# A transformer block in fp32: the third branch's attention scores as two fp32r passes over split operands

### Which function is being tuned?

```python
def dsa_attention(q, k, v, q_idx, k_idx, w_idx, bias_tab, q_g, k_g):
    q = rms_norm(q, q_g) * (HEAD_DIM ** -0.5)
    k = rms_norm(k, k_g)
    ...
        _, sel = lax.top_k(score, top_k)
        k_sel = gather(k, sel)
        v_sel = gather(v, sel)
        bias = bias_tab[t5_bucket(sel - q_pos[None, :, None])]
        ok = (sel // CHUNK) <= q_chunk[None, :, None]
        s = jnp.einsum('bqhd,bqkd->bqhk', qb, k_sel).astype(jnp.float32)
        s = s + jnp.swapaxes(bias, -1, -2).astype(jnp.float32)
        s = jnp.where(ok[:, :, None, :], s, NEG)
        p = jax.nn.softmax(s, axis=-1)
        return jnp.einsum('bqhk,bqkd->bqhd', p.astype(v.dtype), v_sel)
```

### What does the change do?

In branch C the keys are split once per layer into a high part `ck_hi` (fp32r, the rounded keys) and a low part `ck_lo` (the rest), both on the two row halves alike. Three slots ahead of a job, ScalarE writes the high part of each of its two query heads on the head's row half and VectorE the low part on the other half (`query_hi`, `query_lo`). The scores of a head are then two fp32r matmuls of 128 rows into the same bank, one with `ck_lo` and one with `ck_hi`. The buffers lie in space that is free at that time (`ikT` after the index scores, an unused quarter of `work`, `ytmp`). A and B are unchanged.

```diff
--- before.py
+++ after.py
@@ -133,6 +133,7 @@
 N_JOBS = (A_HEADS + (B_HEADS + C_HEADS) // 2) * TT
 JOBS = [Job(g) for g in range(N_JOBS)]
 A_JOBS = A_HEADS * TT
+C_FIRST = A_JOBS + B_HEADS // 2 * TT
 SLOTS = N_JOBS + 3
 ROWS_SCALED, ROWS_TURNED = 4, 5
 
@@ -276,12 +277,17 @@
         xn = mixed[:, :, :].rearrange("p (t a) n -> p t (a n)", a=2)
         chunk_rows = (ptmp[:, :, :], mixed[:, 0:TT, :])
 
+        ytmp_low = low_twin("ytmp_low", [P, SEQ], F32R)
         ytmp = sb("ytmp", [P, SEQ])
         oT_hi = sb("oT_hi", [P, 4, SEQ], F32R)
         oT_lo = sb("oT_lo", [P, 4, SEQ], F32R)
         o_rows = sb("o_rows", [P, 2, TT, P])
         probs = sb("probs", [P, 4, SEQ])
         pT = sb("pT", [P, 2, SEQ])
+        ck_hi, ck_lo = ikT[:, :], work_low[:, 5, 2]
+
+        cq_parts = [work_low[:, 5, 3, 0:2 * P], work_low[:, 5, 3, 2 * P:4 * P], ytmp_low[:, 0:2 * P],
+                    ytmp_low[:, 2 * P:4 * P]]
         held = [aqT, akT]
         gates = [[gT[:, dt, :] for dt in range(KT)], [mixed[:, dt, :] for dt in range(KT)],
                  [av[:, dt, :] for dt in range(4)] + [bqT[:, dt, :] for dt in range(4)]]
@@ -490,7 +496,8 @@
         chunk_normed = sem("chunk_normed")
         t_done = sem("t_done")
         t_free = sem("t_free")
-        idx_hi = sem("idx_hi")
+        high_parts = sem("high_parts")
+        c_split = sem("c_split")
         idx_done = sem("idx_done")
         relu_done = sem("relu_done")
         relu_used = sem("relu_used")
@@ -511,7 +518,6 @@
         y2_hi = sem("y2_hi")
         x_back = sem("x_back")
         dve = [sem(f"dve_{l}") for l in range(DEPTH)]
-        wrhi_done = sem("wrhi_done")
         wr_split = sem("wr_split")
         logits_done = sem("logits_done")
         parts_copied = sem("parts_copied")
@@ -561,8 +567,8 @@
         early_sems = [par, row_par, gain_in, x_gained, gain_spread, gain_ready, hi_by_left, *raw_in, split_hi, split_done, unit_used, par_turned, pcol_ready,
                       lam_summed, lam_exped, gains_ready, ss_act, ss_dve, ms_done, rs_done, xn_done, nt_done,
                       nhi_done, nlo_done, g_done, g_free, chunk_copied, squared, reduced, cms_done, crs_done,
-                      chunk_normed, t_done, t_free, idx_hi, idx_done, relu_done, relu_used, s_done, soft_done, exp_done,
-                      p_ready, pv_done, o_free, oms_done, ors_done, o_scaled, ohi_done, *bias_in, x_back, wrhi_done,
+                      chunk_normed, t_done, t_free, high_parts, c_split, idx_done, relu_done, relu_used, s_done, soft_done, exp_done,
+                      p_ready, pv_done, o_free, oms_done, ors_done, o_scaled, ohi_done, *bias_in, x_back,
                       wr_split, logits_done, parts_copied, logits_summed, xn_out, picked, counted, onehot_ready,
                       slots_in, slots_counted, slots_known, halves_known, first_hot, stair_in, *pair_in,
                       pair_set, y2_sum, y2_hi]
@@ -1187,7 +1193,14 @@
                     pe.wait_ge(soft_done, g)
                 q, k = {"A": (aqT, akT[:, job.u, :]), "C": (cqT, ckT),
                         "B": (bqT, bkT[:, 2 * job.u // (B_HEADS // B_KV), :])}[job.name]
+                if job.name == "C":
+                    pe.wait_ge(c_split, g - C_FIRST + 2)
                 for m in range(2):
+                    if job.name == "C":
+                        parts = cq_parts[job.i][:, m * P:(m + 1) * P]
+                        nc.tensor.matmul(S[m][:, cols], parts, ck_lo[:, keys], start=True, stop=False)
+                        last = nc.tensor.matmul(S[m][:, cols], parts, ck_hi[:, keys], start=False, stop=True)
+                        continue
                     r = slice(HD * m, HD * (m + 1))
                     last = nc.tensor.matmul(S[m][:, cols], q[r, job.u, job.i * P:(job.i + 1) * P], k[r, keys],
                                             start=True, stop=True)
@@ -1595,7 +1608,7 @@
                     k_gain = {"A": 1, "B": 3, "C": 5}
                     if name == "I" and b:
                         dst, src = (ikT[:, :], src) if b == 1 else (iqT[:, b - 2, :], src[:, 0:SEQ - P])
-                        nc.scalar.activation(dst, src, ACT.Copy).then_inc(idx_hi, 1)
+                        nc.scalar.activation(dst, src, ACT.Copy).then_inc(high_parts, 1)
                         fills[0] += 1
                         continue
                     if name == "I":
@@ -1637,6 +1650,16 @@
                                          ACT.Copy).then_inc(t_free, 1)
                     return
                 nc.scalar.activation(pT_bufs[job.g % 2][:, m, 0:job.nk], T[0][:, 0:job.nk], ACT.Copy).then_inc(t_free, 1)
+
+            def query_hi(job):
+
+                if job.i + C_FIRST < job.g:
+                    act.wait_ge(s_done, SCORED[job.g - TT])
+                for m in range(2):
+                    r = slice(HD * m, HD * (m + 1))
+                    last = nc.scalar.activation(cq_parts[job.i][r, m * P:(m + 1) * P],
+                                                cqT[r, job.u, job.i * P:(job.i + 1) * P], ACT.Copy)
+                last.then_inc(high_parts, 1)
 
             def pair_hi(q, src):
                 act.wait_ge(g_done, 4 * (dense_chunk("y", q // 4, 1) + 1))
@@ -1657,6 +1680,8 @@
                         exps(job_at(s - 1))
                     if turning and turning.turns == 2:
                         copy_turned(turning, 1)
+                    if job_at(s + 3) and job_at(s + 3).name == "C":
+                        query_hi(job_at(s + 3))
                     ended = job_at(s - 3)
                     if ended and ended.pair is not None and ended.i == TT - 1:
                         act.wait_ge(pv_done, valued(ended.g))
@@ -1785,6 +1810,8 @@
                         chunk_roots(c)
                     for n in range(4, 12 if c == 1 else 4):
                         index_relu(n)
+                    if c == 1:
+                        nc.scalar.activation(ck_hi, ckT, ACT.Copy).then_inc(high_parts, 1)
                 attention()
 
                 act.wait_ge(g_free, 4 * OUT_CHUNK)
@@ -1969,7 +1996,7 @@
 
             def index_lo(b):
 
-                v.wait_ge(idx_hi, b)
+                v.wait_ge(high_parts, b)
                 bank = turn_banks[b % 4]
                 parts = (slice(32, 64), slice(96, 128)) if b == 1 else (slice(64, 128),)
                 for r in parts:
@@ -2123,7 +2150,20 @@
                 nc.vector.scalar_tensor_tensor(hT_lo[:, dt, :], G[dt % 4][:, :], 0.5, hT_hi[:, dt, :].bitcast(F32),
                                                ALU.mult, ALU.subtract).then_inc(g_free, 1)
 
+            def query_lo(job):
+
+                v.wait_ge(high_parts, T_BLOCKS["I"] + job.g - C_FIRST + 1)
+                for m in range(2):
+                    r, other = slice(HD * m, HD * (m + 1)), slice(HD * (1 - m), HD * (2 - m))
+                    cols = slice(m * P, (m + 1) * P)
+                    last = nc.vector.tensor_tensor(cq_parts[job.i][other, cols],
+                                                   cqT[r, job.u, job.i * P:(job.i + 1) * P],
+                                                   cq_parts[job.i][r, cols].bitcast(F32), ALU.subtract)
+                last.then_inc(c_split, 1)
+
             def attention():
+                v.wait_ge(high_parts, T_BLOCKS["I"])
+                nc.vector.tensor_tensor(ck_lo, ckT, ck_hi.bitcast(F32), ALU.subtract).then_inc(c_split, 1)
                 for s in range(SLOTS):
                     for q, slot in SPLIT_SLOT.items():
                         if slot == s:
@@ -2132,6 +2172,8 @@
                         soft(job_at(s))
                     if job_at(s - 1) and s != SCALED_BETWEEN:
                         post(job_at(s - 1))
+                    if job_at(s + 3) and job_at(s + 3).name == "C":
+                        query_lo(job_at(s + 3))
                     ended = job_at(s - 3)
                     if ended and ended.name == "A":
                         if ended.g % 2:
```

### What did one profiled run look like?

How to read it: one execution, slowest core, us unless ns; L and a number is a source line. 1 busy time by engine, 2 the same in 40 slices (tenths; PEclk the granted TensorE clock), 3 DMA queues, 4 the chain that set the end, 5 groups by cost and what they waited for, 6 DMA issues and landing times.

```text
span 1375.7 us, 19997 instructions
## 1 busy us (share of the span) xinstructions
PE 1341.9 (98%) x6992; PEld 1054.8 (77%) x6992; DVE 929.7 (68%) x2019; ACT 598.7 (44%) x1250; POOL 789.9 (57%) x599
## 2 busy tenths in 40 slices
PE   7999999999999999999789999999999999999997
PEld 5888877777777877778578887777777778777784
DVE  4598866646684357999447887666467741599992
ACT  4433333343433145777444332433434421477771
POOL 4666645444345665768656575554444457557783
PEclk9999999999999999999899999999999999999999
DMA  5436422223221579999633242222322128699994
GB/s 156 132 104 172 123 84 75 72 69 106 85 68 62 197 280 343 366 372 364 152 114 93 61 123 92 75 69 74 86 87 91 62 77 290 233 379 367 360 333 106
DMA packets 115065, 225.34 MB, mean 164 GB/s; under 512 B 18666, under 2 KB 28324, under 8 KB 114958
## 3 DMA queue, kind: packets, MB, share of 16 engines
q1 hardware_dynamic: 102526, 198.64, 42.9%
q0 software_dynamic: 9936, 16.81, 5.3%
q10 hardware_dynamic: 2496, 8.52, 1.6%
HBM read 216.52 MB, written 31.25 MB: 180 GB/s over the span
## 4 chain that ended last, share of the span: by engine, by line
PE 86%; DVE 8%; ACT 2%; POOL 1%; issue 1%; DMA 1%; POOLq 0%; SPq 0%; ACTq 0%; DVEq 0%
PE bank L996 22%; PE bank L998 21%; PE bank L997 21%; PE bank L1192 4%; PE bank L1313 3%; PE bank L1204 3%; PE bank L1225 3%; PE bank L1273 2%; PE bank L1215 1%; PE bank L1146 1%; POOL w_lo L847 1%; DVE score L1995 1%; DVE probs L2065 1%; DVE mixed L1956 1%; DVE mixed L1872 1%
## 5 line engine op out<-in xcount | busy, mean ns | idle before, releaser
L841 POOL TENSOR_SCALAR w_hi<-raw 128x1024 fp32r<-128x1024 f32 (+2 forms) x142 | 148.7, 1047 | 402.6 <-PE bank L998 400.0
L847 POOL TENSOR_TENSOR w_lo<-raw,w_hi 128x512 fp32r<-128x512 f32 (+2 forms) x288 | 361.9, 1277 | 16.4 <-ACT w_hi L1776 4.6
L997 PE MATMUL bank<-w_hi,hT_lo 128*128 128x512 f32 (+2 forms) x696 | 258.5, 371 | 0.0
L996 PE MATMUL bank<-w_lo,hT_hi 128*128 128x512 f32 (+2 forms) x576 | 215.6, 374 | 2.5 <-DVE hT_lo L1880 1.0
L998 PE MATMUL bank<-w_hi,hT_hi 128*128 128x512 f32 (+2 forms) x576 | 211.6, 367 | 0.0
L996 PE MATMUL bank<-hT_lo,w_hi 128*128 128x512 f32 x384 | 159.4, 415 | 0.0
L998 PE MATMUL bank<-hT_hi,w_hi 128*128 128x512 f32 x384 | 150.7, 392 | 0.0
L997 PE MATMUL bank<-hT_hi,w_lo 128*128 128x512 f32 x384 | 150.2, 391 | 0.0
L997 PEld LDWEIGHTS bank<-w_hi,hT_lo 128*128 128x128 f32 x696 | 131.3, 189 | 20.3
L996 PEld LDWEIGHTS bank<-w_lo,hT_hi 128*128 128x128 f32 x576 | 108.5, 188 | 23.1 <-issue 1.9
L998 PEld LDWEIGHTS bank<-w_hi,hT_hi 128*128 128x128 f32 x576 | 108.3, 188 | 17.8
(11 more groups left out here) (367 smaller groups left out, 2917.4 us busy)
## 6 DMA issues: line engine op xcount, KB each, us to landing
raw<-in_w_gate SPq DMA_DIRECT2D x48, 512.0 KB, 3.9
work<-in_w_ff_gate SPq DMA_DIRECT2D x46, 512.0 KB, 6.4
work<-in_w_ff_up SPq DMA_DIRECT2D x46, 512.0 KB, 9.0
work<-in_w_ff_down SPq DMA_DIRECT2D x23, 1024.0 KB, 9.7
raw<-in_w_in SPq DMA_DIRECT2D x40, 512.0 KB, 3.7
raw<-in_w_branch SPq DMA_DIRECT2D x24, 512.0 KB, 3.6
w_lo_raw<-in_w_ff_down SPq DMA_DIRECT2D x10, 1024.0 KB, 8.9
X<-in_w_ff_gate SPq DMA_DIRECT2D x20, 512.0 KB, 6.0
```

The source lines that it names most:

```text
L841: nc.gpsimd.tensor_scalar(w_hi[:, two, :, 0:w], raw[:, slot, :, 0:w], 1.0, 0.0, ALU.mult, ALU.add).then_inc(split_hi, 1)
L847: last = nc.gpsimd.tensor_tensor(w_lo[:, two, kk, 0:w], raw[:, slot, kk, 0:w], w_hi[:, two, kk, 0:w].bitcast(F32), ALU.subtract)
L996: nc.tensor.matmul(out_ap, s_hi, m_lo, start=start, stop=False)
L997: nc.tensor.matmul(out_ap, s_lo, m_hi, start=False, stop=False)
```

### What were the times without the change?

| | |
|---|---|
| time, median of 3 runs | 1377.67 us (1377.3 to 1379.5) |
| the profiled execution | 1377.52 us, span 1375.7 us |
| mean granted TensorE clock | 0.993 of full |
| TensorE busy | 1341.9 us (98%) |
| VectorE busy | 929.7 us (68%) |
| ScalarE busy | 598.7 us (44%) |
| GpSimd busy | 789.9 us (57%) |
| chain that ended last | TensorE 86%, VectorE 8%, ScalarE 2% |
| busy by stretch, 330 to 425 us (95.00 us): TensorE, VectorE, ScalarE | 94.51, 66.47, 38.05 us at granted clock 1.00 |
| all score matmuls (L1192, three branches, two layers) | 64.0 us busy, 384 instructions |

### What did the forecast say?

TensorE was taken as the bound: 0.37 us plus 0.08 us at three places, 0.6 us a unit, 5 us over eight, less 1 us of stalls and a third of 1.9 us, gave 1374.3 us, range 1370.8 to 1378.2.

### What happened to the run time?

Run time went up by 1.3%.

The kernel after the change takes 1395.45 us (median of 4 runs, 1394.2 to 1396.37) against 1377.49 us before (the three runs above and one more): 1.0128 times the time, 95% interval 1.0116 to 1.0139. That is 18 us slower, and outside the range that was forecast.

What follows compares the result with a forecast made beforehand.

Steps and rivals of the forecast that it cites:

- What TensorE's stream loses, the span should lose.: First layer's stretch ending with branch C: TensorE, busy 94.51 of 95.00 us, sets the time, so its savings shorten the span.
- The gain itself: Scores of branch C, per unit of four jobs: 0.6 us saved, 5 us over eight units.
- the step into the old form: Ahead of job 3: four transposes into the 64-row form, 0.52 us, go; 0.08 us counted as gain at three places.
- a straight line through wider ones: Branch C's fp32r matmuls: 0.06 us at 128 columns, from 0.12 at 256 and 0.24 at 512; 2.40 us a unit.
- this case, 1.9 us in all: 128-column fp32r matmuls of branch C keep the 0.12 us of 256 columns: 1.9 us lost, a third of it deducted.
- VectorE has 28.53 us idle in that stretch, so I allow 1 us of new stalls.: First layer's stretch ending with branch C: VectorE's idle time takes two added subtractions a job, costing 1 us of stalls.
- The way to the other side: VectorE, held by ScalarE's copy, frees banks 0.8 us late in each of eight units: 1379 us; no chance of its own.

### Why was the prediction wrong?

**Main cause.** Splitting the queries costs VectorE two subtractions a job, and in the third unit of branch C of each layer VectorE had no room for them. Before the change it was busy 20.02 of the unit's 22.35 us. Four jobs a unit at 0.59 us would add 2.36 us and fill the rest. The subtractions of the three jobs that ran within it took 4.38 us (1.56, 2.23 and 0.59 us), the first two beside GpSimd's work; then the mask additions, now late, fall beside GpSimd's subtraction of weight parts and take 3.40 us instead of 1.28 us. TensorE, fed in order, waits in that unit and at its end 0.98 us for a bank, 3.77 us for one job's probabilities and 0.47 us for a maximum, and runs for some 7 us at 1.2 GHz, the lower of its two clocks (granted clock 0.52 from 402.69 to 409.69 us). From the start of that unit to the middle of the next, the first layer became 9.4 us longer and the second 9.1 us, 18.5 us in all. With the splits kept and the old score matmuls put back the kernel took 1397.05 us, so the splits are what costs; with only the three splits of a layer left out that fall into that stretch it took 1383.16 us, and with all splits in place but GpSimd's subtraction left out for the two weight units beside it 1383.32 us. So it is the place that makes them dear: either change gives back 12 of the 18 us.

**"What TensorE's stream loses, the span should lose."** The prediction read TensorE's 94.51 of 95.00 us busy as room for a gain. It held up to the second unit: with splits for the first unit alone, the second unit was 0.37 us shorter. It failed in the third, where VectorE was the next limit: TensorE, being quicker, waited 0.79 and 0.66 us for VectorE, whose scaling of the probabilities took 2.67 us beside GpSimd instead of 1.63 us, and the granted clock fell to 0.89 from 401 to 411 us. This kernel took 1379.43 us, 1.0015 times the time before. Faster scores brought no gain even with most of the splitting left out.

**The gain itself** was put at 0.6 us a unit. With splits for the first unit alone, the first two units of the first layer were 0.06 and 0.37 us shorter, those of the second layer 0.43 and 0.38 us. The job with 512 keys fell from 1.58 to 1.36 us with its transposes, of which the four transposes alone fell from 0.52 to 0.35 us, so the step into the old form was there. But fp32r matmuls of 128 columns started 0.12 us apart, as those of 256 columns do, instead of the 0.06 us that a straight line through wider ones gives; the prediction named this case, 1.9 us in all, and took only a third of it off. The whole of it leaves 0.36 us a unit.

**"VectorE has 28.53 us idle in that stretch, so I allow 1 us of new stalls."** This is the step that failed. The 28.53 us are a sum over 95 us. Taken by units, idle time was 2.33 us in the unit that mattered, and from 391 to 401 us, across its end, VectorE was busy 9.79 of 10 us. New stalls of TensorE in this stretch came to 6.8 us in the first layer alone, and the low clock came on top. The split's subtractions were given no price: 0.59 us a job where nothing disturbs them, 9.4 us in a layer, and 2.23 us for one job where GpSimd runs beside.

**The way to the other side** was named as VectorE being held by ScalarE's copy, 0.8 us in each of eight units, 1379 us. VectorE did fall behind, but the copy was a small part: with the copy made one slot earlier the kernel still took 1391.92 us. And the loss isn't spread over eight units; it lies in the third and the start of the fourth unit of each layer.

**GpSimd's part** was not foreseen. With the low-part subtractions of two weight units left out and every split in place, the kernel took 1383.32 us. The Trainium skill, "SBUF — State Buffer", section "SBUF: two separate sides", says that a VectorE operation in a two-port mode, or with two SBUF inputs against a GpSimd operation that reads SBUF, takes a port pair shared with GpSimd as an exclusive lock: whichever of the two starts first holds it for the whole instruction, and the other blocks fully. The trace agrees: the pair of mask additions that began 0.09 us after GpSimd's 2.95 us pair took 3.40 us, and 1.29 us without it. Both pairs together were done in 3.49 us, near the 3.79 us that 2.51 and 1.28 us make one after the other.

Open is the rest of some 6 us that both of these runs (three splits left out, GpSimd's low parts left out) keep over the kernel before. Their traces still show TensorE waiting for VectorE in the first layer: 0.72 us in the second unit, 1.5 to 1.7 us in and right behind the third, and 1.0 us in the fourth. With splits for the first unit alone the waits of 0.72 and 1.0 us are gone, so they come with the later splits. No run took them away one by one.

### What carries over to other kernels?

Before moving work from a full engine to one with idle time, read that idle time unit by unit, not as a share of the stage: VectorE's 30% idle was 2.33 us in the one unit of 22.35 us that counted. Price every helper operation that a faster matmul form needs, at the place in the in-order stream where it will stand, and ask what it pushes aside: here it pushed mask additions with two SBUF inputs into GpSimd's subtraction, and 1.28 us became 3.40 us. A stall of TensorE can be charged twice: here some 7 us at the lower clock followed the waits of 3.77 and 0.47 us.

### What did the runs show of the hardware?

- After the waits of 3.77 and 0.47 us, dense matmuls of 512 columns started 0.43 us apart instead of 0.23 us, and the granted clock from 401 to 411 us was 0.66 on average. TensorE's timeline of the kernel after:

```profile
408.41 0.63 PE L1004 MATMUL bank<-hT_hi,w_hi 128*128 128x512 f32 x1
408.83 0.63 PE L1002 MATMUL bank<-hT_lo,w_hi 128*128 128x512 f32 x1
...
409.95 0.39 PE L1002 MATMUL bank<-hT_lo,w_hi 128*128 128x512 f32 x1
410.18 0.39 PE L1003 MATMUL bank<-hT_hi,w_lo 128*128 128x512 f32 x1
```

  512 columns in 0.43 us make 1.2 columns a ns, the lower level of 1.2 GHz; in 0.23 us they make 2.2, close to the upper level of 2.4 GHz. The Trainium skill, "TensorE: Matmul & The Clock Gate", section "What's actually happening", says that the clock has two rates only, these two. The trace agrees: the spacings in these rows are 0.42 us and 0.23 us. The fall isn't fixed by the length of a wait alone: after waits of 0.79 and 0.66 us the clock fell in the run with the splits of the first unit alone (0.89 from 401 to 411 us) and stayed at 1.00 in the run with three splits left out.

- fp32r matmuls of 128 rows start 0.12 us apart at 128 columns as at 256.
- A VectorE subtraction of 64 by 128 elements took 0.29 us, and up to 1.37 us beside GpSimd.
- Operations with one SBUF input were slowed too: the scaling of two tiles of 128 by 384 took 0.75 us in the kernel after and 2.67 us beside GpSimd in the run with splits for the first unit alone.
